# A mixer and expert layer on one core: order of the token tiles in the first phase, and the PSUM banks of its pooled and gate blocks

## The chip, the cores and the metric

One NeuronCore of a Trainium2 chip runs the whole program. The metric is the device time of one execution in microseconds (us). TensorE is called PE in rows, VectorE DVE, ScalarE ACT, GpSimd POOL; SP is the engine that issues most transfers.

## The reference

The layer takes 1024 latent tokens and 256 context tokens of width 1024. What the change touches is its head:

```python
sh1x, sc1x, g1x, ... = adaln(c, w_mod, b_mod)         # silu(c) @ w_mod + b_mod, split in six
ux = modulate(rms_norm(hx, norm1_g), sh1x, sc1x)      # 1024 tokens
uc = modulate(rms_norm(hc, norm1_g), sh1c, sc1c)      # 256 context tokens
zx = ux @ w_in                                        # w_in has 7680 columns
pooled_j = centred_pool_residual(zx[pool group j], window 2, 4, 8, 16) @ w_pool[j]
gates = sigmoid(zx[gate columns])
```

After it come a bidirectional gated recurrence over eight heads, a merge of both branches, an output projection, a mixture of 16 experts that choose their tokens, and a last norm. They are not touched.

## The kernel before

The program is six phases, one block of five instruction streams each: front, heads, merge, project, experts and final. All engines meet at the end of a phase. The change lies in `phase_front`, the first 253 us.

**Tokens.** Ten tiles of 128 tokens (eight latent, two context) are loaded in five pairs by SP (L222). For each pair ScalarE squares the two tiles with a running sum (L423), VectorE makes the mean (L493), GpSimd the root (`root`, L258), VectorE scales the two tiles in place (L498), and TensorE turns each by eight transposes into one of three PSUM tiles, `turned` = `ps_z[0]`, `ps_z[1]`, `ps_y` (`turn_x`, L328). From there one engine takes the turned tile into `ux`, channels on partitions (`take`): ScalarE the even tiles (L416), between the squares of later pairs; VectorE the odd ones (L488), ahead of the scales of each pair. Tile i needs tile i − 3 to have been taken.

**Parameters.** ScalarE issues the loads of the identity, the two conditioning vectors (L399, L400) and the parameter rows (L401 to L406), makes the sigmoid of the vectors (L409), waits for VectorE's small constants (L474 to L481), makes a second sigmoid for the lower bounds (L411), and only then squares. TensorE turns the parameter rows (L351) ahead of all tiles.

**Modulation.** Four chunks of 512 columns of `w_mod` are multiplied by the vectors into the bank `ps_row` (L340), copied out by VectorE (L505) and turned into columns in the bank `ps_col` (L347). The first chunk stands behind all tiles in TensorE's order. VectorE makes scales from the columns (L513, L517), ScalarE applies them to `ux` (L433), VectorE splits the result into a head and a tail of fewer bits (L524, L526).

**Blocks.** A block is 128 columns of `w_in` times 1024 tokens, as 48 matmuls of head and tail parts (`matmul3`, L86 to L88). Its weights are loaded by SP and split by GpSimd (`split`, L264 and L266), each split waiting until the block two before it is done. Four pooled blocks come first. The first two go together into `ps_z[0]` and `ps_z[1]`, the third and fourth into the same two, each as soon as VectorE has copied the block there before it into `colpad` (L545, counted by `v_taken`). VectorE then adds rows and columns of the grid (L553, L563), multiplies by inverse counts (L571) and subtracts (L576); TensorE multiplies the result by `w_pool` (`pool_product`, L319). Then come eleven gate blocks, ten of them in a hardware loop of five rounds, alternately in `ps_z[0]` and `ps_z[1]`, each emptied by a sigmoid on ScalarE (L453). The loop is entered behind

```python
for n in range(TOGETHER, NG):
    pe.wait_ge(v_taken, n - 1)
    project(n, n % 2)
    pool_product(n - 2)
pe.wait_ge(v_taken, NG)
```

Of the kernel before, what the change touches and what calls it, by code (L numbers as in the profile page):

```python
# [90 lines left out]
def phase_front(nc, dram, keep, ux, ux_head, ux_tail, first):  # L91
# [9 lines left out]
    TOGETHER = 2  # L101
    with ExitStack() as ctx:
# [42 lines left out]
        ps_row = psum("ps_row", [P, N512])  # L145
        ps_col = psum("ps_col", [P, N512])
        turned = [ps_z[0], ps_z[1], ps_y]

        s_param = sem("a_param_landed")
# [54 lines left out]
        @block.sync  # L204
        def _(sp):
            def load(n):

                done = s_raw2 if n == 2 else s_raw[n % 2]
                sp.dma_start(raw_of(n), w_in[:, :, P_OFF + n * P:P_OFF + (n + 1) * P]).then_inc(done, 16)

            def load_wmod(n):

                for h in range(2):
                    slot = (2 * n + h) % WSLOTS
                    if 2 * n + h >= WSLOTS:
                        sp.wait_ge(pe_mod, 2 * n + h - WSLOTS + 1)
                    src = wm_v[:, h * (KT // 2):(h + 1) * (KT // 2), CHUNKS[n] * N512:(CHUNKS[n] + 1) * N512]
                    sp.dma_start(wmod[:, slot, :, :], src).then_inc(s_wm[slot], 16)

            for b in range(PAIRS):  # L220
                src = dram["x"][0, 2 * b * P:2 * (b + 1) * P, :] if 2 * b < NT else dram["ctx"][0]
                sp.dma_start(xt[:, 2 * b:2 * b + 2, :], src.rearrange("(t p) d -> p t d", p=P)).then_inc(s_x[b], 16)  # L222
            load(0)
            load(1)
            for n in range(NMOD):
                load_wmod(n)
            load(2)
            sp.wait_ge(pool_tail, 2)
            load(3)
            sp.wait_ge(pe_turned, NMOD)  # L230
            sp.dma_start(wpool[:], dram["w_pool"].rearrange("a j ci co -> ci (a j) co")).then_inc(s_const, 16)
            sp.dma_start(icount[:], dram["icount"].broadcast_to([P, NG, T])).then_inc(s_const, 16)

            def load_gate(b, slot):
                at = GA_OFF + (NFILL + b) * P
                at = at if isinstance(b, int) else sp.snap(at)
                sp.wait_ge(pool_tail, NG + b - 1)
                sp.dma_start(w_raw[:, slot, :, :], w_in[:, :, bass.ds(at, P)]).then_inc(s_raw[slot], 16)

            with sp.Fori(0, NB // 2) as m:  # L240
                load_gate(2 * m, 0)
                load_gate(2 * m + 1, 1)
            load_gate(NB - 1, 0)
            sp.wait_ge(pool_tail, 3)
            for n in range(2):
                src = w_in[:, n * (KT // 2):(n + 1) * (KT // 2), BLOCKS[0]:BLOCKS[0] + P]
                sp.dma_start(first["raw"][:, n], src).then_inc(first["landed"][n], 16)
# [43 lines left out]
        def _(pe):  # L291
# [6 lines left out]
            def project(n, slot):  # L298

                pe.wait_ge(pool_tail, n + 1)  # L300
                for half in range(2):
                    for k in range(KT):
                        if isinstance(n, int) and n < NG:
                            last = products(n, k, half, ps_z[slot])
                        else:
                            last = matmul3(pe, ps_z[slot][:, half * N512:(half + 1) * N512],
                                           (w_head[:, slot, k, :], w_tail[:, slot, k, :]),
                                           (ux_head[:, k, half * N512:(half + 1) * N512], ux_tail[:, k, half * N512:(half + 1) * N512]),
                                           k == 0, k == KT - 1)
# [13 lines left out]
            def turn_x(i):  # L323
                pe.wait_ge(v_norm, i + 1)
                if i >= 3:
                    pe.wait_ge(v_xt if (i - 3) % 2 else act_xt, (i - 3) // 2 + 1)
# [23 lines left out]
            pe.wait_ge(s_param, 7 * 16)  # L350
            pe.transpose(ps_col[:, 0:N_PARAM], prow[0:N_PARAM, :], ident[0:N_PARAM, 0:N_PARAM]).then_inc(pe_cols, 1)  # L351
            for i in range(NX):
                turn_x(i)
            pe.wait_ge(v_set, 5)
# [20 lines left out]
            for n in range(TOGETHER, NG):  # L375
                pe.wait_ge(v_taken, n - 1)
                project(n, n % 2)
                pool_product(n - 2)
            pe.wait_ge(v_taken, NG)
            with pe.Fori(0, NB // 2) as m:  # L380
                for g in range(2):
                    pe.wait_ge(act_gate, 2 * m + g + 1)
                    project(NG + 2 * m + g, g)
# [3 lines left out]
            for half in range(2):  # L387
                for k in range(KT):
                    last = matmul3(pe, ps_z[0][:, half * N512:(half + 1) * N512], (w_head[:, 0, k, :], w_tail[:, 0, k, :]),
# [7 lines left out]
        def _(act):  # L397
            act.dma_start(ident[:], dram["ident"]).then_inc(s_param, 16)
            act.dma_start(cvec[:, 0, :], dram["c"].rearrange("a (p k) -> (a p) k", k=KT)).then_inc(s_cvec, 16)  # L399
            act.dma_start(cvec[:, 1, :], dram["c_ctx"].rearrange("(p k) -> p k", k=KT)).then_inc(s_cvec, 16)  # L400
# [9 lines left out]
            act.wait_ge(v_set, 6)  # L410
            act.activation(keep["lb"][:], lbd[:], ACT.Sigmoid).then_inc(act_lb, 1)  # L411

# [5 lines left out]
            for b in range(PAIRS):  # L418
# [5 lines left out]
                if b:  # L424
                    take(2 * (b - 1))
            take(NX - 2)
            act.wait_ge(act_xt, PAIRS)
            act.wait_ge(v_xt, PAIRS)
# [20 lines left out]
            def gate_block(m, g):  # L449
# [3 lines left out]
                act.activation(gate[:, g, :], ps_z[g][:], ACT.Sigmoid).then_inc(act_gate, 1)  # L453
# [14 lines left out]
        def _(v):  # L468
            for g in range(2):
                v.sem_inc(s_gate[g], 16)  # L470
            v.memset(ps_row[:], 0.0).then_inc(v_set, 1)
            v.wait_ge(act_cs, 1)
            for side in range(2):
                v.tensor_tensor(csil[:, :, side], cvec[:, side, :], csig[:, side, :], ALU.mult).then_inc(v_set, 1)  # L474
            v.wait_ge(s_param, 7 * 16)
            v.tensor_reduce(pick[:], ident[:].rearrange("p (g s) -> p s g", g=4)[:, 0:2, :], AX.X, ALU.add).then_inc(v_set, 1)
            v.wait_ge(pe_cols, 1)
            v.tensor_copy(cols[:, 0:N_PARAM], ps_col[:, 0:N_PARAM]).then_inc(v_set, 1)
            v.wait_ge(v_set, 5)
            lbl = cols[:, R_LB:N_PARAM].rearrange("p (a b m) -> p a b m", a=2, b=2)  # L480
            v.tensor_tensor(lbd[:], lbl[:, :, 0, :], lbl[:, :, 1, :], ALU.subtract).then_inc(v_set, 1)  # L481
            v.wait_ge(act_lb, 1)
            v.tensor_scalar(keep["olb"][:], keep["lb"][:], -1.0, 1.0, ALU.mult, ALU.add).then_inc(v_set, 1)
# [6 lines left out]
            for b in range(PAIRS):  # L490
# [3 lines left out]
                if b:  # L494
                    take(2 * b - 1)
# [3 lines left out]
            take(NX - 1)  # L499

            def take_rows(n):
# [3 lines left out]
                v.tensor_copy(mod_rows[:, n % 2, :], ps_row[:]).then_inc(v_rows, 1)  # L505
# [35 lines left out]
            v.wait_ge(s_const, 32)  # L541
            done = 0
            for j, w in enumerate(WINDOWS):
                v.wait_ge(pe_block, j + 1)
                v.tensor_copy(colpad[:, :, PAD:PAD + GRID_W], ps_z[j % 2][:].rearrange("p (r c) -> p r c", c=GRID_W)).then_inc(v_taken, 1)  # L545
# [23 lines left out]

                total = src[:, 0:ROWS, :].rearrange("p r c -> p (r c)")  # L570
# [1711 lines left out]
```

## Time and profile before

| | before |
|---|---|
| median of 3 runs | 2046.54 us (2046.49 to 2047.37) |
| profiled execution | 2043.88 us |
| span of its records | 2042.1 us |
| mean granted clock of TensorE in it | 0.951 |
| TensorE busy | 88% of the span |
| VectorE busy | 64% |
| ScalarE busy | 37% |
| GpSimd busy | 32% |

The span is what the records of the engines cover; the profiled execution's own time is 1.8 us more. The granted clock is a share of full speed, 2.4 GHz; 0.50 stands for the level of 1.2 GHz. In a timeline a row is an instruction or several merged ones, with its start, its duration, and in brackets how long the engine stood idle before and whose work released it.

### The profile page before, as it was taken

Reading aid. Unit: us, or ns where it says so; the run is one execution under the profiler, and the core shown is the slowest. Engines: PE = TensorE matmul, PEld = TensorE weight load, DVE = VectorE, ACT = ScalarE, POOL = GpSimd, SP = SyncE. Lnnn points to the kernel's source line nnn. Section 1 sums busy time; section 2 is a strip of 40 time slices with the busy share of each in tenths; the row PEclk is TensorE's granted clock in tenths of the full one; section 3 lists DMA queues with packets and bytes.
Section 4 is the critical chain, followed back from the end, with each engine's and each line's share of the span. In section 5 each row is a group of like instructions: output and inputs, shape, how many; then the busy total and the mean of one; then the engine's idle time right before and its main releaser. Section 6 shows DMA issues by size and latency. Waiting matters only on the chain. (4 is left out here: it accounts for less than half of the span.)

```text
span 2042.1 us, 28034 instructions
## 1 busy us (share of the span) xinstructions
PE 1801.0 (88%) x10467; PEld 1492.2 (73%) x10467; DVE 1306.7 (64%) x1416; ACT 755.7 (37%) x915; POOL 653.9 (32%) x389
## 2 busy tenths in 40 slices
PE   4979999999999999999977997971899999999992
PEld 3758777878787878878765875851788788787871
DVE  3770025474646556474626885386799999999984
ACT  3201102132222323132322003533577777777762
POOL 2333343152442424151524430005024243332423
PEclk8989989999999999999998998985899999999996
DMA  7312221010110101010108763324899999999995
GB/s 258 131 65 94 94 65 42 17 46 15 46 43 19 51 26 41 21 46 15 63 37 273 243 225 136 124 85 173 310 363 386 382 388 379 389 374 393 379 324 196
DMA packets 172988, 344.98 MB, mean 169 GB/s; under 512 B 9127, under 2 KB 99980, under 8 KB 172814
## 3 DMA queue, kind: packets, MB, share of 16 engines
q1 hardware_dynamic: 160692, 304.38, 40.9%
q0 software_dynamic: 4608, 16.78, 3.2%
q10 hardware_dynamic: 7642, 23.20, 3.1%
q8 instruction: 30, 0.49, 0.1%
q14 instruction: 16, 0.13, 0.0%
HBM read 308.68 MB, written 35.65 MB: 169 GB/s over the span
## 5 line engine op out<-in xcount | busy, mean ns | idle before, releaser
L2069 DVE TENSOR_TENSOR e_w_tail<-e_w_raw,e_w_head 128x2048 fp32r<-128x2048 f32 x122 | 272.5, 2286 | 8.7 <-ACT e_w_head L1982 8.7
L1982 ACT ACTIVATE e_w_head<-e_w_raw 128x2048 fp32r<-128x2048 f32 x128 | 236.3, 1903 | 16.0 <-DMA e_w_raw<-in_w_e_gate 8.6
L86 PE MATMUL h_ps_z<-ux_head,h_w_head 128*128 128x512 f32 (+1 forms) x560 | 209.6, 374 | 0.0
L88 PE MATMUL h_ps_z<-ux_head,h_w_tail 128*128 128x512 f32 (+1 forms) x560 | 204.8, 366 | 0.0
L87 PE MATMUL h_ps_z<-ux_tail,h_w_head 128*128 128x512 f32 (+1 forms) x560 | 204.8, 366 | 0.0
L1891 POOL TENSOR_TENSOR e_settled<-e_zero_u 128x1 uint32<-128x1 uint32 x16 | 122.6, 7665 | 234.1 <-DVE e_rows L2108 234.1
L86 PE MATMUL h_ps_z<-ux_head,first_head 128*128 128x512 f32 (+1 forms) x352 | 136.6, 388 | 19.4 <-POOL h_w_tail L751 14.5
L2074 DVE TENSOR_TENSOR e_w_tail<-e_w_raw,e_w_head 128x2048 fp32r<-128x2048 f32 x64 | 143.7, 2290 | 8.1 <-ACT e_w_head L1988 8.1
L749 POOL TENSOR_TENSOR h_w_head<-h_w_raw,h_zeros 128x512 fp32r<-128x512 f32 x54 | 58.5, 1083 | 257.4 <-PE h_ps_z L88 254.0
L88 PE MATMUL h_ps_z<-ux_head,first_tail 128*128 128x512 f32 (+1 forms) x352 | 132.5, 376 | 0.0
L87 PE MATMUL h_ps_z<-ux_tail,first_head 128*128 128x512 f32 (+1 forms) x352 | 132.4, 376 | 0.0
L86 PEld LDWEIGHTS h_ps_z<-ux_head,h_w_head 128*128 128x128 f32 x560 | 105.8, 189 | 18.4
L1988 ACT ACTIVATE e_w_head<-e_w_raw 128x2048 fp32r<-128x2048 f32 x64 | 118.6, 1905 | 0.2 <-DMA e_w_raw<-in_w_e_down 0.2
L88 PEld LDWEIGHTS h_ps_z<-ux_head,h_w_tail 128*128 128x128 f32 x560 | 105.7, 189 | 17.3
L985 ACT ACTIVATE h_stage<-h_k 128x1024 f32<-128x1024 f32 x56 | 64.4, 1151 | 144.7 <-DVE h_k L1109 116.0
L87 PEld LDWEIGHTS h_ps_z<-ux_tail,h_w_head 128*128 128x128 f32 x560 | 105.9, 189 | 15.8
L86 PE MATMUL e_ps_down<-e_w_head,e_h_head 128*128 128x512 f32 x256 | 103.4, 404 | 15.5 <-DVE e_w_tail L2074 15.5
L1109 DVE TENSOR_TENSOR h_k<-h_k,h_tot_even 128x1024 f32<-128x1024 f32 x32 | 57.3, 1791 | 84.9 <-PE h_ps_x L854 84.9
L86 PE MATMUL e_ps_gate<-e_w_head,e_x_head 128*128 128x512 f32 x256 | 103.0, 402 | 8.2 <-DVE e_w_tail L2069 4.2
L751 POOL TENSOR_TENSOR h_w_tail<-h_w_raw,h_w_head 128x512 fp32r<-128x512 f32 x54 | 107.6, 1992 | 4.2
L86 PE MATMUL b_ps_z<-ux_head,b_w_head 128*128 128x512 f32 x224 | 91.0, 406 | 15.2 <-DVE b_colpad L545 13.0
L87 PE MATMUL e_ps_gate<-e_w_tail,e_x_head 128*128 128x512 f32 x256 | 101.5, 397 | 0.0
(295 smaller groups left out, 4378.5 us busy)
## 6 DMA issues: line engine op xcount, KB each, us to landing
e_w_raw<-in_w_e_gate SPq DMA_DIRECT2D x64, 1024.0 KB, 9.5
e_w_raw<-in_w_e_up SPq DMA_DIRECT2D x64, 1024.0 KB, 7.1
e_w_raw<-in_w_e_down SPq DMA_DIRECT2D x64, 1024.0 KB, 6.8
m_w_mod<-in_w_mod SPq DMA_DIRECT2D x16, 1024.0 KB, 5.6
h_w_raw<-in_w_in SPq DMA_DIRECT2D x54, 256.0 KB, 2.9
first_raw<-in_w_in SPq DMA_DIRECT2D x36, 256.0 KB, 2.8
wmod<-in_w_mod SPq DMA_DIRECT2D x8, 1024.0 KB, 9.7
m_gate<-scr_gates SPq DMA_DIRECT2D x16, 512.0 KB, 4.5
```

What stands on the lines that cost most here:

```text
L86: pe.matmul(out, w[0], x[0], start=start, stop=False)
L87: pe.matmul(out, w[0], x[1], start=False, stop=False)
L88: return pe.matmul(out, w[1], x[0], start=False, stop=stop)
L749: pool.tensor_tensor(w_head[slot], w_raw[slot], zeros[:, 0:1].unsqueeze(2).broadcast_to([P, KT // 2, P]), ALU.add).then_inc(pool_w.sem, 1)
L751: pool.tensor_tensor(w_tail[slot], w_raw[slot], w_head[slot].bitcast(F32), ALU.subtract).then_inc(pool_w.sem, 1)
L985: act.activation(stage[:], pair_ap(k2, l, 0), ACT.Copy).then_inc(act_r.sem, 1)
L1109: v.tensor_tensor(pair_ap(k2, l, 0), pair_ap(k2, l, 0), total_ap(src, l, width, 0, 1, 0), ALU.mult).then_inc(v_r.sem, 1)
L1891: pool.tensor_tensor(settled[:, 1:2], zero_u[:], zero_u[:], ALU.add).then_inc(pool_out, 1)
L1982: act.activation(w_head[:, n % SPLIT], w_raw[:, n % RAW], ACT.Copy).then_inc(act_gu.sem, 1)
L1988: act.activation(w_head[:, (2 * NCH + c) % SPLIT], w_raw[:, (2 * NCH + c) % RAW], ACT.Copy).then_inc(act_d.sem, 1)
L2069: v.tensor_tensor(w_tail[:, n % SPLIT], w_raw[:, n % RAW], w_head[:, n % SPLIT].bitcast(F32), ALU.subtract).then_inc(v_gu.sem, 1)
L2074: v.tensor_tensor(w_tail[:, (2 * NCH + c) % SPLIT], w_raw[:, (2 * NCH + c) % RAW], w_head[:, (2 * NCH + c) % SPLIT].bitcast(F32), ALU.subt ...
```

## The change

- The loads of the two conditioning vectors go from ScalarE's queue to the head of SP's, in front of the tokens. The identity has a semaphore of its own, `s_ident`.
- ScalarE squares all ten tiles in one run, with the wait for the constants and the second small sigmoid behind the third pair. Then it takes tiles 5 to 9. VectorE takes tiles 0 to 4, two ahead of the scales of each pair. VectorE's constants come behind its second pair, its last small one behind all scales.
- TensorE turns the parameter rows behind tile 1.
- `ps_row` and `ps_col` become the two halves of one tensor `ps_w` of two banks. The third pooled block goes there without a wait for VectorE, the fourth into `ps_z[0]`, and the gate blocks alternate between `ps_z[1]` and `ps_w`; the wait for all four copies is replaced by one for two (even gates) or three (odd ones), inside the loop.
- VectorE waits for the inverse counts at its first multiplication by them.

```diff
...
     TOGETHER = 2
+    BY_ACT = 5
...
         ps_y = psum("b_ps_y", [P, T])
-        ps_row = psum("ps_row", [P, N512])
-        ps_col = psum("ps_col", [P, N512])
+        ps_w = psum("b_ps_w", [P, T])
+        ps_row, ps_col = ps_w[:, 0:N512], ps_w[:, N512:T]
+        pooled = [ps_z[0], ps_z[1], ps_w, ps_z[0]]
+        gated = [ps_z[1], ps_w]
...
+        s_ident = sem("a_ident_landed")
...
+            sp.dma_start(cvec[:, 0, :], dram["c"].rearrange("a (p k) -> (a p) k", k=KT)).then_inc(s_cvec, 16)
+            sp.dma_start(cvec[:, 1, :], dram["c_ctx"].rearrange("(p k) -> p k", k=KT)).then_inc(s_cvec, 16)
...
-            def project(n, slot):
+            def project(n, slot, out):
...
                         if isinstance(n, int) and n < NG:
-                            last = products(n, k, half, ps_z[slot])
+                            last = products(n, k, half, out)
                         else:
-                            last = matmul3(pe, ps_z[slot][:, half * N512:(half + 1) * N512],
+                            last = matmul3(pe, out[:, half * N512:(half + 1) * N512],
...
                 pe.wait_ge(v_norm, i + 1)
-                if i >= 3:
-                    pe.wait_ge(v_xt if (i - 3) % 2 else act_xt, (i - 3) // 2 + 1)
+                if 3 <= i < BY_ACT + 3:
+                    pe.wait_ge(v_xt, i - 2)
+                elif i >= BY_ACT + 3:
+                    pe.wait_ge(act_xt, i - BY_ACT - 2)
...
-            pe.wait_ge(s_param, 7 * 16)
-            pe.transpose(ps_col[:, 0:N_PARAM], prow[0:N_PARAM, :], ident[0:N_PARAM, 0:N_PARAM]).then_inc(pe_cols, 1)
+            pe.wait_ge(s_ident, 16)
...
                 turn_x(i)
+                if i == 1:
+                    pe.wait_ge(s_param, 6 * 16)
+                    pe.transpose(ps_col[:, 0:N_PARAM], prow[0:N_PARAM, :], ident[0:N_PARAM, 0:N_PARAM]).then_inc(pe_cols, 1)
...
             for n in range(TOGETHER, NG):
-                pe.wait_ge(v_taken, n - 1)
-                project(n, n % 2)
+                if n == 3:
+                    pe.wait_ge(v_taken, 1)
+                project(n, n % 2, pooled[n])
                 pool_product(n - 2)
-            pe.wait_ge(v_taken, NG)
...
                 for g in range(2):
+                    pe.wait_ge(v_taken, 2 + g)
                     pe.wait_ge(act_gate, 2 * m + g + 1)
-                    project(NG + 2 * m + g, g)
+                    project(NG + 2 * m + g, g, gated[g])
...
                 for k in range(KT):
-                    last = matmul3(pe, ps_z[0][:, half * N512:(half + 1) * N512], (w_head[:, 0, k, :], w_tail[:, 0, k, :]),
+                    last = matmul3(pe, gated[0][:, half * N512:(half + 1) * N512], (w_head[:, 0, k, :], w_tail[:, 0, k, :]),
...
         def _(act):
-            act.dma_start(ident[:], dram["ident"]).then_inc(s_param, 16)
-            act.dma_start(cvec[:, 0, :], dram["c"].rearrange("a (p k) -> (a p) k", k=KT)).then_inc(s_cvec, 16)
-            act.dma_start(cvec[:, 1, :], dram["c_ctx"].rearrange("(p k) -> p k", k=KT)).then_inc(s_cvec, 16)
+            act.dma_start(ident[:], dram["ident"]).then_inc(s_ident, 16)
...
             act.activation(csig[:], cvec[:], ACT.Sigmoid).then_inc(act_cs, 1)
-            act.wait_ge(v_set, 6)
-            act.activation(keep["lb"][:], lbd[:], ACT.Sigmoid).then_inc(act_lb, 1)
...
                     act.activation(junk[:], xt[:, i, :], ACT.Square, accum_out=ssum[:, i:i + 1]).then_inc(act_ss, 1)
-                if b:
-                    take(2 * (b - 1))
-            take(NX - 2)
-            act.wait_ge(act_xt, PAIRS)
-            act.wait_ge(v_xt, PAIRS)
+                if b == 2:
+                    act.wait_ge(v_set, 6)
+                    act.activation(keep["lb"][:], lbd[:], ACT.Sigmoid).then_inc(act_lb, 1)
+            for i in range(BY_ACT, NX):
+                take(i)
+            act.wait_ge(act_xt, NX - BY_ACT)
+            act.wait_ge(v_xt, BY_ACT)
...
                 act.wait_ge(s_gate[g], 16 * (m + 1))
-                act.activation(gate[:, g, :], ps_z[g][:], ACT.Sigmoid).then_inc(act_gate, 1)
+                act.activation(gate[:, g, :], gated[g][:], ACT.Sigmoid).then_inc(act_gate, 1)
...
                 v.sem_inc(s_gate[g], 16)
-            v.memset(ps_row[:], 0.0).then_inc(v_set, 1)
-            v.wait_ge(act_cs, 1)
-            for side in range(2):
-                v.tensor_tensor(csil[:, :, side], cvec[:, side, :], csig[:, side, :], ALU.mult).then_inc(v_set, 1)
-            v.wait_ge(s_param, 7 * 16)
-            v.tensor_reduce(pick[:], ident[:].rearrange("p (g s) -> p s g", g=4)[:, 0:2, :], AX.X, ALU.add).then_inc(v_set, 1)
-            v.wait_ge(pe_cols, 1)
-            v.tensor_copy(cols[:, 0:N_PARAM], ps_col[:, 0:N_PARAM]).then_inc(v_set, 1)
-            v.wait_ge(v_set, 5)
-            lbl = cols[:, R_LB:N_PARAM].rearrange("p (a b m) -> p a b m", a=2, b=2)
-            v.tensor_tensor(lbd[:], lbl[:, :, 0, :], lbl[:, :, 1, :], ALU.subtract).then_inc(v_set, 1)
-            v.wait_ge(act_lb, 1)
-            v.tensor_scalar(keep["olb"][:], keep["lb"][:], -1.0, 1.0, ALU.mult, ALU.add).then_inc(v_set, 1)
+            v.memset(ps_row, 0.0).then_inc(v_set, 1)
+            def constants():
+                v.wait_ge(act_cs, 1)
+                for side in range(2):
+                    v.tensor_tensor(csil[:, :, side], cvec[:, side, :], csig[:, side, :], ALU.mult).then_inc(v_set, 1)
+                v.wait_ge(s_ident, 16)
+                v.tensor_reduce(pick[:], ident[:].rearrange("p (g s) -> p s g", g=4)[:, 0:2, :], AX.X, ALU.add).then_inc(v_set, 1)
+                v.wait_ge(pe_cols, 1)
+                v.tensor_copy(cols[:, 0:N_PARAM], ps_col[:, 0:N_PARAM]).then_inc(v_set, 1)
+                v.wait_ge(v_set, 5)
+                lbl = cols[:, R_LB:N_PARAM].rearrange("p (a b m) -> p a b m", a=2, b=2)
+                v.tensor_tensor(lbd[:], lbl[:, :, 0, :], lbl[:, :, 1, :], ALU.subtract).then_inc(v_set, 1)
...
                 if b:
-                    take(2 * b - 1)
+                    for i in (2 * b - 2, 2 * b - 1):
+                        if i < BY_ACT:
+                            take(i)
...
                     v.tensor_scalar(xt[:, i, :], xt[:, i, :], rstd[:, i:i + 1], None, ALU.mult).then_inc(v_norm, 1)
-            take(NX - 1)
+                if b == 1:
+                    constants()
+            v.wait_ge(act_lb, 1)
+            v.tensor_scalar(keep["olb"][:], keep["lb"][:], -1.0, 1.0, ALU.mult, ALU.add).then_inc(v_set, 1)
...
                     v.wait_ge(pe_turned, n - 1)
-                v.tensor_copy(mod_rows[:, n % 2, :], ps_row[:]).then_inc(v_rows, 1)
+                v.tensor_copy(mod_rows[:, n % 2, :], ps_row).then_inc(v_rows, 1)
...
             v.wait_ge(pool_zero, 4)
-            v.wait_ge(s_const, 32)
...
                 v.wait_ge(pe_block, j + 1)
-                v.tensor_copy(colpad[:, :, PAD:PAD + GRID_W], ps_z[j % 2][:].rearrange("p (r c) -> p r c", c=GRID_W)).then_inc(v_taken, 1)
+                v.tensor_copy(colpad[:, :, PAD:PAD + GRID_W], pooled[j][:].rearrange("p (r c) -> p r c", c=GRID_W)).then_inc(v_taken, 1)
...
+                if j == 0:
+                    v.wait_ge(s_const, 32)
...
```

## Rows read from the trace of the kernel before

**Rows 1.** The page's table of busy time: us, share of the span, instructions
```profile
PE 1801.0 (88%) x10467; PEld 1492.2 (73%) x10467; DVE 1306.7 (64%) x1416; ACT 755.7 (37%) x915; POOL 653.9 (32%) x389
```

**Rows 2.** Timeline of VectorE, 0 to 72 us: start, duration, what, idle before and releaser
```profile
12.01 0.27 DVE L478 COPY cols<-ps_col 128x101 f32<-128x101 f32 x1 [0.32 <-PE ps_col L351]
...
16.04 1.42 DVE L498 TENSOR_SCALAR xt<-xt,rstd 128x1024 f32<-128x1024 f32 x2 [0.89 <-POOL rstd L258]
...
20.56 1.23 DVE L488 COPY ux<-b_ps_z 128x1024 f32<-128x1024 f32 x1 [2.99 <-PE b_ps_z L328]
21.71 1.41 DVE L498 TENSOR_SCALAR xt<-xt,rstd 128x1024 f32<-128x1024 f32 x2
...
35.83 3.90 DVE L498 TENSOR_SCALAR xt<-xt,rstd 128x1024 f32<-128x1024 f32 x2
```

**Rows 3.** One line's instructions, L222, the loads of the tokens
```profile
L222 SPq DMA_DIRECT2D xt<-in_x x4: 444/458/684, 0.8 to 2.3; - x4
...
DMA to landing us min/median/max: 5.2/9.7/13.7
```

**Rows 4.** Windows: busy time and count by engine, granted clock, DMA share, GB/s
```profile
31.00:32.00 1.00, 0.87 (x4) 0.87 (x5) 0.82 (x3) 0.00 (x0) 0.10 (x1) 0.50 0.00 0
123.00:126.00 3.00, 3.00 (x9) 2.32 (x8) 2.93 (x3) 0.00 (x0) 0.00 (x0) 0.50 0.00 0
```

**Rows 5.** Timeline of TensorE, 0 to 60 us
```profile
16.85 3.68 PE L328 MATMUL b_ps_z<-ident,xt 128*128 128x128 f32 x16 [4.88 <-DVE xt L498]
...
39.78 1.75 PE L328 MATMUL b_ps_z<-ident,xt 128*128 128x128 f32 x8 [0.56 <-DVE xt L498]
41.46 1.90 PE L340 MATMUL ps_row<-wmod,csil 128*2 128x512 f32 x16
```

**Rows 6.** Timeline of TensorE, 83 to 128 us
```profile
83.70 0.50 PE L86 MATMUL b_ps_z<-ux_head,first_head 128*128 128x512 f32 x1
...
94.73 1.88 PE L319 MATMUL b_ps_y<-b_resid,b_wpool 128*128 128x512 f32 x4
96.05 0.79 PE L86 MATMUL b_ps_z<-ux_head,b_w_head 128*128 128x512 f32 x1
...
98.52 0.39 PE L86 MATMUL b_ps_z<-ux_head,b_w_head 128*128 128x512 f32 x1
...
107.45 1.88 PE L319 MATMUL b_ps_y<-b_resid,b_wpool 128*128 128x512 f32 x4
122.35 0.79 PE L86 MATMUL b_ps_z<-ux_head,b_w_head 128*128 128x512 f32 x1 [13.02 <-DVE b_colpad L545]
...
126.35 0.47 PE L86 MATMUL b_ps_z<-ux_head,b_w_head 128*128 128x512 f32 x1
```

**Rows 7.** Timeline of ScalarE, 0 to 70 us
```profile
1.25 0.49 ACTq L399 DMA_DIRECT2D cvec<-in_c  x1
...
12.63 1.04 ACT L423 ACTIVATE junk<-xt 128x1024 f32<-128x1024 f32 x1
...
15.04 1.06 ACT L423 ACTIVATE junk<-xt 128x1024 f32<-128x1024 f32 x1
```

**Rows 8.** Timeline of GpSimd, 0 to 70 us
```profile
32.56 1.90 POOL L264 TENSOR_TENSOR b_w_head<-b_w_raw,b_zero 128x1024 fp32r<-128x1024 f32 x1
34.53 2.34 POOL L266 TENSOR_TENSOR b_w_tail<-b_w_raw,b_w_head 128x1024 fp32r<-128x1024 f32 x1
```

**Rows 9.** Timeline of VectorE, 80 to 140 us
```profile
92.37 1.23 DVE L545 COPY b_colpad<-b_ps_z 128x1024 f32<-128x1024 f32 x1
...
105.02 1.23 DVE L545 COPY b_colpad<-b_ps_z 128x1024 f32<-128x1024 f32 x1
```

**Rows 10.** Timeline of GpSimd, 80 to 140 us
```profile
110.76 3.20 POOL L266 TENSOR_TENSOR b_w_tail<-b_w_raw,b_w_head 128x1024 fp32r<-128x1024 f32 x1
```

**Rows 11.** Timeline of ScalarE, 140 to 160 us
```profile
146.54 1.02 ACT L453 ACTIVATE b_gate<-b_ps_z 128x1024 f32<-128x1024 f32 x1 [9.88 <-PE b_ps_z L88]
...
157.62 1.02 ACT L453 ACTIVATE b_gate<-b_ps_z 128x1024 f32<-128x1024 f32 x1 [10.05 <-PE b_ps_z L88]
```

## The prediction, made before the change was run

> **What bounds the kernel now.** I read the profile's first table, then the timeline engine by engine over the first 260 us, because every edit lies in the first phase. TensorE is busy 1801 of 2042 us [rows 1], so time is won only where it stands idle or runs at the half clock and nothing later is tied to an absolute time. Two such places are touched.
>
> The first is the tile stage. VectorE's steps for the token pairs begin at 16.04, 21.71 and 35.83 us [rows 2]: each turns a pair into normalised tiles, but waits in between to take a tile out of PSUM, and ScalarE puts a take between its pairs of squares. The data is not the reason. The five loads of tokens landed after 5.2 us at the earliest and 13.7 at the latest [rows 3], that is at about 6.0 us for the first (issued at 0.8) and 16.7 us for the last (issued at 3.0, some 0.7 behind the row's last start), one each 2.7 us; at 31 to 32 us the DMA engines moved nothing [rows 4]. The modulation's matmuls, which need the last tile's transposes behind them on TensorE, start at 41.46 us [rows 5], though their first weights had landed before 31 us.
>
> The second place is the third and fourth pooled block. TensorE ends its work at about 109 us and waits 13.02 us for VectorE's copy of the fourth block, only then the first gate block starts, at 122.35 us [rows 6]. Its first nine matmuls take 4.00 us (to 126.35); the granted clock of that stretch is 0.50, which is the level of 1.2 GHz [rows 4].
>
> **The tile stage after the change.** The two loads of the conditioning vectors go from ScalarE's queue to the head of SP's. Two issues there cost about 1.0 us (one of them took ScalarE 0.49 us [rows 7]), so I put all five loads of tokens 1.0 us later: 7.0, 9.7, 12.4, 15.0 and 17.7 us. Bounds: 0 (these small loads were among the same traffic before) and +5.2 us, had the tokens to wait for one whole landing (the shortest of [rows 3]); I take 1.0, nearest to the issue row, since nothing waits for them to land. The Trainium skill, page "DMA: Bandwidth & Descriptors", section "Anatomy of one DMA — SWDGE (gpsimd) path", gives a fixed cost of about 2.0 us for each DMA of that path; were that served one after another, the tokens would come 4 us late and the gain would be 3 us less than my sum. Its section "Queues, rings and completion order" says that descriptors are consumed in ring order with no barrier between data, which speaks for 1.0; no row before shows vectors ahead of tokens.
>
> On ScalarE the parameter loads move up by 1.0 us. The sigmoid of the vectors, formerly with nothing to do but wait, ends before 7.0. Squares: 2.4 us a pair (12.63 to 15.04, rows 7), so pair 0 from 7.1 to 9.5 us, where before they waited until 12.63 behind the second small sigmoid, and this one for the parameters. Pairs 1 and 2 follow their loads, to 12.2 and 14.9 us. Then ScalarE waits for the constants. Queued behind that wait are four squares; VectorE waits for them, at its third and fourth mean.
>
> VectorE and TensorE from 9.5 us, on spacings of [rows 2, 5]:
> - mean 9.55, scale at +1.06 (0.17 for itself and the 0.89 of wait in row 16.04): 10.6. Transposes 0.81 us behind it (16.04 to 16.85): 11.4. The sixteen took 3.68 us: 15.05 us. VectorE takes tiles 0 and 1 behind them, to 16.25.
> - scales 2 and 3, 1.41 us (row 21.71): 17.65. Constants, now here: 0.25 for two products, 0.17, then 0.27 (row 12.01) and 0.17 and gaps, 1.0 us in all: 18.6. Their parameters were there by 12.0 us before; now TensorE turns them behind tile 1, at 15.5. ScalarE's sigmoid follows at 18.7 and its last four squares end at 23.7, in time for both means (22.4 and 25.6).
> - mean 0.17 and two takes at 1.2 (row 20.56): 21.1. Scales: 22.5. Mean; take of tile 4, whose transposes start at 21.9 and last 1.1 to 1.75 us: 24.2 to 24.9. Scales: 25.6 to 26.3. Mean and root (1.06): 26.6 to 27.3.
> - Now the cover goes away: GpSimd starts on the weights the moment the last root is done (step from 32.56) [rows 8]. Before, the last two scales began at 35.83 under this work and took 3.90 us where 1.41 is usual: the first could run once a GpSimd step ended at 36.87 (34.53 + 2.34), the second one step later, so that the transposes of tile 9 start at 39.78 [rows 5, 8]. So each scale goes in between GpSimd's steps. After the change: step 26.5 to 28.4, scale to 28.95, step (2.4) to 31.35, scale to 31.85; a cold take of tile 4 makes it 32.55. Transposes and start of the modulation +1.78: 33.6 to 34.3, middle 34.0.
>
> Gain 41.46 − 34.0 = **7.5 us**. The modulation has its weights: the loads went on to about 31 us before, 32 now. Its later loads are released by its own matmuls, the pooled products by the modulation, the gathering of constants for the pooling (now awaited only at the first multiplication) lands long before 75 us: all that moves with it. What moves off the last takes costs nothing, ScalarE takes tiles 5 to 9 while VectorE waits for GpSimd. The small VectorE operation for the lower bounds may wait for a GpSimd step until 33.9, covered by the modulation, whose first rows come at 35.9. Bounds: 3.3 us (loads 5.2 us later instead of 1.0) to 11 us (VectorE's scale comes ahead of GpSimd's first step, 2.2 us; quicker first transposes, 1.7).
>
> **The pooled and gate blocks.** The third block no longer waits for a copy (it starts at 83.70 [rows 6], 0.44 us behind the matmul before it, where 0.23 is the pace): **0.2 us**. Blocks 3 and 4 and their small products stay as they are: the product of block 2's pooling needs VectorE's result at about 105.0 (its next copy starts at 105.02 [rows 9]), and is issued at 107.45: 2.4 us of margin, unmoved. The first gate block writes into banks freed by the second copy (from 92.37, rows 9), and starts behind the product: 1.32 us after it (94.73 to 96.05), so at 108.77 instead of 122.35: **13.6 us**. Its first nine matmuls take 2.47 us (96.05 to 98.52) instead of 4.00 (122.35 to 126.35): **1.5 us**. The second gate block needs the third copy, at 106.3, and TensorE comes at 119.8: 13 us of cover. Its weights end at 113.96 (110.76 + 3.20) [rows 10]. Those of the third gate block were made when VectorE's pooling was nearly over, now they fall under it, from 120 us; I price them at 6.3 us as twice the row's 3.20, so 126.3, where TensorE wants them at 131: covered. VectorE's pooling still ends 100 us before its last product is used.
>
> Entering the loop was hidden by the 13 us. No row shows it on TensorE; the loop's own return costs 0.1 us (146.54 to 157.62 is 11.08 [rows 11]; 48 matmuls at 0.229 make 10.98, the pace being 39 in 98.52 to 107.45). Bounds 0 and 0.4 (four returns), I take 0.2. The third wait in each block of the loop is for something long done; bound 0 to 0.1 us (a return) a block, taken as 0, as the blocks run without a gap.
>
> **Sum**: 7.5 + 0.2 + 13.6 + 1.5 − 0.2 = 22.6 us. The profiled execution took 2043.88 us (span 2042.1), 2.66 less than the median 2046.54; its successor should be near 2021.3. On the median: 2046.54 − 22.6 = **2023.9 us**.
>
> **Rivals.**
> 1. *The tile stage keeps its time.* The loads come up to 5.2 us late, or the squares behind the constants hold VectorE's fourth mean. For it: VectorE's chain is one row of waits, and ScalarE now stops for it. Against: 1.1 us of slack there. Only the second place counts: 2046.5 − 15.1 = 2031.4, with 3.3 us of the first 2028.1. Chance 0.18.
> 2. *VectorE gets in ahead of GpSimd and the clock stays high*, gain 11 instead of 7.5: 2020.4. Against: GpSimd's root and first step stand back to back. Chance 0.09.
> 3. *The change does not do what it says*: the wait for the copy stays, in the gate that uses the modulation's banks. Against: that gate waits for the third copy at 106.3. Price: only 7.7 us are left, 2038.8. Chance 0.02.
> 4. *Slower.* The clock takes it back: a TensorE without its pauses is granted less later. The mean granted clock is 0.951; 1801 us of work cost more than the 22.6 gained once it falls by 1.3%, below 0.939, and at 0.93 the time would be 2046.5 − 22.6 + 41 = 2065. Against: the gate blocks ran one behind the other at the quick pace throughout (rows 11). Chance 0.03.
> My forecast has the other 0.68.
>
> **Range.** The first place gives 3.3 to 11, the second 14 to 15.5, and the three runs lie within 0.9 us: 2018 to 2031 holds the forecast, the second rival and most of the first. About 0.2% (4 us) is what a measurement can tell from no change: faster 0.95, within it 0.02, slower 0.03.
>
> **What would show it.** Squares from 7 us; ten scales ended by 32 us with the last two longer than 1.4 us together; modulation at 34 us; no wait of TensorE for the pooling's copy; first gate block 1.3 us behind the second pooled product, at a granted clock of 1.00; the next phase at 253 − 22.6 = 230.5 us. I am wrong if the modulation starts after 37 us or before 31, if the first gate block waits for weights or a copy, or if the phases behind change length by more than 3 us.

## The result, and the profile after

The changed kernel took 2017.91 us (median of four runs, 2016.79 to 2020.13) against 2046.66: 28.8 us less, ratio 0.9868, 95% interval 0.9855 to 0.9880. Measured twice more it gave 0.9869 (0.9852 to 0.9885) and 0.9883 (0.9864 to 0.9901). The prediction was 2023.9 us, 22.6 less, with 2018 to 2031 as its range: the sign and the two places were right, and the size was 6 us short. The first median stands at the lower edge of the range, 0.09 us under the 2018; the two later ones, 2018.76 and 2019.71 us, stand just inside it.

Where the time went, by phases (each begins with SP's first transfer of its own), in the three profiles of either kernel:

| us | first phase | heads | merge | project, experts | final | span |
|---|---|---|---|---|---|---|
| before | 253.0 | 818.2 | 162.5 | 783.7 | 24.8 | 2042.1 |
| before, 2nd | 257.0 | 818.4 | 163.0 | 785.8 | 24.8 | 2049.0 |
| before, 3rd | 256.3 | 815.5 | 162.7 | 783.2 | 24.8 | 2042.5 |
| changed | 228.4 | 814.0 | 163.0 | 784.9 | 24.5 | 2014.8 |
| changed, 2nd | 232.8 | 814.2 | 162.0 | 783.2 | 24.5 | 2016.8 |
| changed, 3rd | 231.1 | 813.9 | 163.3 | 782.8 | 24.6 | 2015.6 |

The first phase is 24.7 us shorter on the mean, and the heads phase 3.3 us, though no instruction of it was changed. The phases behind it give 0.8 us together, no more than two profiles of one kernel differ by.

**Tile stage.** ScalarE's timeline, start, duration, what:

```profile
7.00 1.06 ACT L429 ACTIVATE junk<-xt 128x1024 f32<-128x1024 f32 x1 [1.33 <-DMA xt<-in_x]
...
9.60 1.06 ACT L429 ACTIVATE junk<-xt 128x1024 f32<-128x1024 f32 x1 [0.27 <-DMA xt<-in_x]
...
18.20 0.22 ACT L432 ACTIVATE lb<-lbd 128x16 f32<-128x16 f32 x1 [3.70 <-DVE lbd L490]
18.32 1.04 ACT L429 ACTIVATE junk<-xt 128x1024 f32<-128x1024 f32 x1
```

The squares start with their data, and the lower bounds' sigmoid stands behind the sixth. VectorE:

```profile
10.42 1.42 DVE L507 TENSOR_SCALAR xt<-xt,rstd 128x1024 f32<-128x1024 f32 x2 [0.89 <-POOL rstd L264]
...
18.15 1.22 DVE L495 COPY ux<-b_ps_y 128x1024 f32<-128x1024 f32 x1
...
22.34 1.22 DVE L495 COPY ux<-b_ps_z 128x1024 f32<-128x1024 f32 x1 [0.45 <-PE b_ps_z L336]
...
25.78 5.14 DVE L507 TENSOR_SCALAR xt<-xt,rstd 128x1024 f32<-128x1024 f32 x2 [0.81 <-POOL rstd L264]
30.83 1.86 DVE L511 TENSOR_SCALAR olb<-lb 128x16 f32<-128x16 f32 x1
```

GpSimd:

```profile
25.71 1.90 POOL L270 TENSOR_TENSOR b_w_head<-b_w_raw,b_zero 128x1024 fp32r<-128x1024 f32 x1
27.68 2.68 POOL L272 TENSOR_TENSOR b_w_tail<-b_w_raw,b_w_head 128x1024 fp32r<-128x1024 f32 x1
```

TensorE:

```profile
11.32 3.65 PE L336 MATMUL b_ps_z<-ident,xt 128*128 128x128 f32 x16 [11.32 <-DVE xt L507]
...
22.14 1.85 PE L336 MATMUL b_ps_y<-ident,xt 128*128 128x128 f32 x8
...
28.21 1.09 PE L336 MATMUL b_ps_y<-ident,xt 128*128 128x128 f32 x8 [1.33 <-DVE xt L507]
30.97 1.09 PE L336 MATMUL b_ps_z<-ident,xt 128*128 128x128 f32 x8 [1.67 <-DVE xt L507]
31.99 1.90 PE L348 MATMUL b_ps_w<-wmod,csil 128*2 128x512 f32 x16
```

To be read against [rows 2, 5, 7, 8]. The constants took 0.7 us (17.47 to the take at 18.15). The last two scales, begun at 25.78 just behind GpSimd's step at 25.71, took 5.14 us for the 1.41 of an undisturbed pair, as each waits for the end of a step; the small operation at 30.83 took 1.86 for the same reason. The last tile's transposes took 1.09 us where they had 1.75 before. The modulation starts at 31.99, not 41.46.

**Pooled and gate blocks.** TensorE, VectorE, GpSimd and ScalarE in turn:

```profile
98.03 1.88 PE L325 MATMUL b_ps_y<-b_resid,b_wpool 128*128 128x512 f32 x4
99.34 0.80 PE L86 MATMUL b_ps_z<-ux_head,b_w_head 128*128 128x512 f32 x1
99.98 0.40 PE L87 MATMUL b_ps_z<-ux_tail,b_w_head 128*128 128x512 f32 x1
```

```profile
83.27 1.22 DVE L556 COPY b_colpad<-b_ps_z 128x1024 f32<-128x1024 f32 x1
...
95.91 1.22 DVE L556 COPY b_colpad<-b_ps_w 128x1024 f32<-128x1024 f32 x1
...
111.74 1.22 DVE L556 COPY b_colpad<-b_ps_z 128x1024 f32<-128x1024 f32 x1
...
123.20 8.74 DVE L574 TENSOR_TENSOR b_rowsum<-b_rowsum 128x1792 f32<-128x1792 f32 x3
```

```profile
113.53 3.50 POOL L272 TENSOR_TENSOR b_w_tail<-b_w_raw,b_w_head 128x1024 fp32r<-128x1024 f32 x1
...
125.00 4.07 POOL L272 TENSOR_TENSOR b_w_tail<-b_w_raw,b_w_head 128x1024 fp32r<-128x1024 f32 x1
```

```profile
111.03 1.03 ACT L461 ACTIVATE b_gate<-b_ps_z 128x1024 f32<-128x1024 f32 x1 [9.97 <-PE b_ps_z L88]
...
121.93 1.03 ACT L461 ACTIVATE b_gate<-b_ps_w 128x1024 f32<-128x1024 f32 x1 [9.88 <-PE b_ps_w L88]
```

Where the rows before have 13.02 us of idle time and nine matmuls in 4.00 us [rows 6], the first gate block now starts 1.31 us behind the product, 12.4 us ahead of the fourth copy (111.74), and its matmuls come at the quick pace. GpSimd's splits and VectorE's pooling disturb each other more than before (4.07 us for a tail that took 2.4 undisturbed, 8.74 us for three sums that took 5.08), and no gate block waits for either.

**Heads.** TensorE has a pause of 3.00 us some 45 us into this phase in every profile. First the kernel before, its timeline and a window (the granted clock is the third number from the end of the row):

```profile
298.12 0.77 PE L86 MATMUL h_ps_z<-ux_head,first_head 128*128 128x512 f32 x1 [3.00 <-POOL h_w_tail L751]
298.68 0.63 PE L87 MATMUL h_ps_z<-ux_tail,first_head 128*128 128x512 f32 x1
```

```profile
299.00:301.00 2.00, 2.00 (x6) 1.52 (x6) 2.00 (x2) 0.00 (x0) 1.92 (x2) 0.50 0.45 131
```

Then the changed kernel:

```profile
272.93 0.47 PE L86 MATMUL h_ps_z<-ux_head,first_head 128*128 128x512 f32 x1 [3.00 <-POOL h_w_tail L764]
273.24 0.40 PE L87 MATMUL h_ps_z<-ux_tail,first_head 128*128 128x512 f32 x1
```

```profile
274.40:276.40 2.00, 2.00 (x10) 1.68 (x9) 2.00 (x2) 0.00 (x0) 2.00 (x1) 1.00 0.38 112
```

The wait is the same, for the same weights. But in the kernel before the clock had fallen to 0.50 behind it, and twelve matmuls came every 0.43 us; in the changed kernel they came every 0.23. From the first matmul behind the pause to the fortieth after it the kernel before took 11.9, 12.0 and 10.8 us in its three profiles, the changed one 9.2 in each: 2.4 of the 3.3 us. The other 0.9 us lie in the last part of the phase, 90.9 us in each profile of before and 89.9 in each of the changed kernel; but two of the variants below, the banks alone and the three edits together, took 90.9 there too, so the change alone does not account for it.

### The profile page after: what moved, and what is told of

Same layout as the page of the kernel before. It is cut to its first block and busy times, and to the rows that moved or that the text cites. A ratio compares the mean times of both kernels' runs of the same rounds, so it can differ in the third digit from the quotient of the medians.

```text
span 2014.8 us, 28040 instructions
## 1 busy us (share of the span) xinstructions
PE 1797.3 (89%) x10467; PEld 1489.8 (74%) x10467; DVE 1314.9 (65%) x1416; ACT 755.4 (37%) x915; POOL 656.6 (33%) x389
## 5 line engine op out<-in xcount | busy, mean ns | idle before, releaser
L87 PEld LDWEIGHTS h_ps_z<-ux_tail,h_w_head 128*128 128x128 f32 x560 | 105.7, 189 | 15.7
L88 PE MATMUL e_ps_gate<-e_w_head,e_x_tail 128*128 128x512 f32 x256 | 101.2, 395 | 0.0
```

The costliest lines, as they stand in the source:

```text
L87: pe.matmul(out, w[0], x[1], start=False, stop=False)
L88: return pe.matmul(out, w[1], x[0], start=False, stop=stop)
```

## The experiments

**The changed kernel again** (no edit).

> The changed kernel once more. Theory A: the first phase is 24.6 us shorter every time (228.4 us), and the other 2.7 us of the profiled pair (span 2042.1 to 2014.8) are the luck of where TensorE's clock stands after a 3.00 us pause some 45 us into the heads phase: it fell to 0.50 for 7 us in the kernel before and stayed at 1.00 in the changed one. Then the first phase is again 228.4 +- 0.5 us, the heads phase is anything from 813 to 819 us, and the ratio to before lies at 0.986 to 0.988 with single runs up to 3 us apart. Theory B: the heads phase gains 4.2 us for good, because of what the change does: 814 us again, with the clock at 1.00 behind that pause.

Ratio 0.9869, runs 3.3 us apart; heads 814.2 us. But the first phase took 232.8 us, not 228.4, so theory A's 228.4 +- 0.5 missed. The modulation began at 33.45, 1.5 us later, as the transposes of the third and fourth tile ran at the slow pace (1.97 and 1.88 us for 1.10 and 1.04). Another 3.0 us went between the modulation's last rows and the first pooled copy, 24.0 us instead of 21.0. There VectorE rounds a stretch of `ux` to its head (L536) while GpSimd clears two buffers (L280, L281). In the first profile:

```profile
55.90 1.51 DVE L536 CAST ux_head<-ux 128x1280 fp32r<-128x1280 f32 x1
59.00 0.51 PE L86 MATMUL b_ps_z<-ux_head,b_w_head 128*128 128x512 f32 x1 [1.99 <-DVE ux_tail L538]
```

and in this one:

```profile
57.38 3.25 DVE L536 CAST ux_head<-ux 128x1280 fp32r<-128x1280 f32 x1
62.22 0.80 PE L86 MATMUL b_ps_z<-ux_head,b_w_head 128*128 128x512 f32 x1 [3.73 <-DVE ux_tail L538]
```

That operation took 3.25 us and TensorE waited 3.73 for what follows it, in this profile alone of all fourteen here (1.51 and 1.99 or 2.00 in the others): 1.7 of the 3.0 us. The rest is the clock behind that wait: still 0.50 from 66 to 68 us, where the first profile had 1.00 from 64 on. So the first profile's modulation was early, and this one's way to the first copy unusually slow. The run decides nothing on theory B.

**Each half alone.** For the tiles, in the changed kernel:

```diff
-        pooled = [ps_z[0], ps_z[1], ps_w, ps_z[0]]
-        gated = [ps_z[1], ps_w]
+        pooled = [ps_z[0], ps_z[1], ps_z[0], ps_z[1]]
+        gated = [ps_z[0], ps_z[1]]
...
-                if n == 3:
-                    pe.wait_ge(v_taken, 1)
+                pe.wait_ge(v_taken, n - 1)
...
+            pe.wait_ge(v_taken, NG)
             with pe.Fori(0, NB // 2) as m:
                 for g in range(2):
-                    pe.wait_ge(v_taken, 2 + g)
```

> Only the token tiles, squares, constants and the move of the vectors' loads; pooled and gate blocks keep their two banks pairs and the wait for all four copies. Theory A (the two parts add): the modulation starts at 32.0 us, TensorE waits 13.0 us for the fourth copy, first phase 253.0 - 9.3 = 243.7 us, time 9 to 12 us under before (2034.5 to 2037.5). Rival C (the parts overlap, VectorE's pooling is pushed by the tiles): first phase longer than 245 us.

2034.16 us, ratio 0.9951 (0.9938 to 0.9965), which is 10 us of 2045.5. TensorE waited 13.05 us for the fourth copy:

```profile
115.48 0.79 PE L86 MATMUL b_ps_z<-ux_head,b_w_head 128*128 128x512 f32 x1 [13.05 <-DVE b_colpad L555]
```

The first phase took 248.3 us, 4.6 more than expected: 1.6 us is a later modulation (33.61), 0.6 us the way from there to the first copy, 0.5 us the way from that copy to the first gate's sigmoid, and 1.9 us lie behind it in the gate blocks, whose matmuls came every 0.233 us instead of 0.229 at a granted clock of 1.00. This last has no explanation here, and no other profile shows it. So rival C's number came (over 245 us), but not its mechanism: VectorE's pooling kept its length (the fourth copy 38.35 us behind the first, 38.36 in the kernel before). What each of the edits in this half gives was not separated, beyond the two that have their own runs below.

For the banks, in the kernel before, the lines of the diff on `ps_w`, `pooled`, `gated`, `project` and `v_taken`, and nothing else:

> Only the third pooled block and the gates in the modulation's banks; tiles as before. Theory A: the modulation starts at 41.5 us, no wait for the fourth copy, first gate block 1.3 us behind the second pooled product, first phase 253.0 - 15.3 = 237.7 us, time 14 to 18 us under before (2028.5 to 2032.5). Rival C: the gain of the whole needed both, and this one gives less than 13 us.

2029.06 us, ratio 0.9923 (0.9907 to 0.9938), which is 15.7 us; the first gate block came at once, and the first phase took 240.3 us, 2.6 more than expected, 2.0 of them a later modulation (43.46). The halves make 0.9951 × 0.9923 = 0.9874, the whole 0.9869: within their intervals they add, and rival C falls.

**The wait kept, the banks too**: in the changed kernel

```diff
-                    pe.wait_ge(v_taken, 2 + g)
+                    pe.wait_ge(v_taken, NG)
```

> The changed kernel with every gate block waiting for all four copies. The third block still goes into the modulation's banks without a wait. Theory A: those banks give nothing by themselves (0.2 us), the whole gain of the second part is the first gate's missing wait: TensorE waits 13 us again, with nine matmuls at the half clock behind it, and the first phase is 15 us longer than the changed kernel's, 243 to 248 us. Rival: the third block's own start gives a few us, and the first phase is 240 us or less.

TensorE's only long wait there:

```profile
114.66 0.79 PE L86 MATMUL b_ps_z<-ux_head,b_w_head 128*128 128x512 f32 x1 [13.21 <-DVE b_colpad L556]
```

One execution took 2035.90 us. First phase 245.5 us, 14.7 above the changed kernel's mean. So the extra banks are worth only what they free: the gate's wait.

**GpSimd's split behind the scales**, in the changed kernel:

```diff
+            pool.wait_ge(v_norm, NX)
             split(0, raw_of(0), head_of(0), tail_of(0), s_raw[0], 16)
```

> The changed kernel, with GpSimd's first weight split waiting until all ten tiles are scaled. Theory D: the last two scales take 5.14 us instead of 1.41 only because GpSimd's steps hold something that VectorE's scale needs; then they take 1.4 us, the last transposes start at 27.3 instead of 31.0 and the modulation at 28.3 instead of 32.0; GpSimd's four steps end near 36 us, still ahead of the first block. The modulation's weights may then be late (they landed up to 32 us), so 2 to 3.7 us less than the changed kernel. Rival E: the scales are slow for another reason (a transfer into SBUF, or ScalarE's takes): they stay at 5 us, and the delayed split costs up to 2 us.

VectorE, then TensorE:

```profile
27.14 1.42 DVE L508 TENSOR_SCALAR xt<-xt,rstd 128x1024 f32<-128x1024 f32 x2 [0.81 <-POOL rstd L264]
28.47 0.17 DVE L512 TENSOR_SCALAR olb<-lb 128x16 f32<-128x16 f32 x1
```

```profile
28.88 1.04 PE L337 MATMUL b_ps_z<-ident,xt 128*128 128x128 f32 x8
29.84 1.90 PE L349 MATMUL b_ps_w<-wmod,csil 128*2 128x512 f32 x16
```

1.42 us instead of 5.14: theory D stands, rival E falls. The modulation starts at 29.84, 3.6 us before that of the changed kernel on the same chip; 1.5 us behind the expected 28.3, as VectorE had waited 1.32 us for the fifth tile's transposes at the half clock. 2015.68 us against 2018.76, ratios 0.9851 and 0.9869, whose intervals overlap: in the profile it is plain, in the time it is likely. The Trainium skill, page "SBUF — State Buffer", section "Who interferes with whom", has this as an exclusive lock on a shared pair of ports, held for a whole instruction by whichever of VectorE's two-port operations and GpSimd came first; both traces agree.

**The vectors' loads back on ScalarE's queue**, in the changed kernel:

```diff
-            sp.dma_start(cvec[:, 0, :], ...)
-            sp.dma_start(cvec[:, 1, :], ...)
...
             act.dma_start(ident[:], dram["ident"]).then_inc(s_ident, 16)
+            act.dma_start(cvec[:, 0, :], ...)
+            act.dma_start(cvec[:, 1, :], ...)
```

> The changed kernel with the two loads of the conditioning vectors back on ScalarE's queue, behind the identity. By the prediction's term the tokens are then issued 0.9 us sooner, but the sigmoid of the vectors, ahead of all squares on ScalarE, waits for vectors that travel among tokens: they landed 7.2 us after issue in the kernel before, at 8.96. So the squares start near 9 us instead of 7.0, and the tile stage is 1 to 2 us longer: modulation at 33.5 to 35. Rival: the vectors at the head of SP's queue only held the tokens back; then the squares start at 6.1 and all comes 0.9 us earlier.

ScalarE:

```profile
8.98 0.21 ACT L418 ACTIVATE csig<-cvec 128x16 f32<-128x16 f32 x1 [2.45 <-DMA cvec<-in_c_ctx]
9.10 1.04 ACT L429 ACTIVATE junk<-xt 128x1024 f32<-128x1024 f32 x1
```

The sigmoid waits for the vectors until 8.98 and the squares start at 9.10 instead of 7.00; the modulation at 34.40. So that small move is worth 2.1 us at the squares. At the modulation the 34.40 stands beside 31.99, 33.45 and 34.19 of the changed kernel, and the one execution took 2015.38 us, no more than the changed kernel does: in the whole time no run shows the gain. In the changed kernel the tokens are issued 0.9 us later and land as quickly as before: from the issue at 1.67 to the square at 7.00 it is 5.3 us.

**No stop in the squares**, in the changed kernel:

```diff
-                if b == 2:
+                if b == PAIRS - 1:
                     act.wait_ge(v_set, 6)
```

> The changed kernel with ScalarE's wait for the constants and its second small sigmoid behind all ten squares instead of behind the sixth. By the prediction the four squares that wait have 1.1 us of slack to VectorE's fourth mean, so nothing on VectorE moves: squares end 3.7 us sooner, the last scales and the modulation start within 0.3 us of the changed kernel's, apart from what the clock does to the transposes. Rival 1 of the prediction (that wait sets the stage): 1 us or more sooner.

ScalarE's last square, and VectorE's last scales:

```profile
18.65 1.06 ACT L429 ACTIVATE junk<-xt 128x1024 f32<-128x1024 f32 x1
```

```profile
25.86 5.14 DVE L507 TENSOR_SCALAR xt<-xt,rstd 128x1024 f32<-128x1024 f32 x2 [0.81 <-POOL rstd L264]
```

The last square starts 3.25 us sooner and VectorE not at all (25.86 against 25.78): the slack was there, and of the prediction's rival 1 the part on this stop falls. The squares gained 3.25 us and not the expected 3.7, as the last pair then waited for its data.

**The kernel before, twice more.**

> The kernel before, profiled again. In the first profile its heads phase took 818.2 us, with the clock at 0.50 for 7 us behind a 3.00 us pause of TensorE; the changed kernel, and each half of the change, took 813.2 to 814.9 with the clock at 1.00 there. Theory A (luck of each execution): the heads phase of this profile may come out at 813 to 816 us with the clock at 1.00 behind that pause, from the same kernel. Theory B (the change does it for good): 818 us and 0.50 again.

> The same as the run before it, a third profile of the kernel before: theory A expects heads phases that differ by up to 5 us among the three profiles, and a first phase of 253 +- 3 us; theory B expects three within 1 us of 818.

One execution each, 2050.82 and 2044.35 us. The first phases took 257.0 and 256.3 us, the heads phases 818.4 and 815.5, with the clock at 0.50 behind the pause in both. So neither theory's numbers came in full: the clock fell again, which speaks for B, but the third heads phase is not within 1 us of 818, as its fall was shorter (seven matmuls 0.43 us apart).

**And with two squares more:**

```diff
+            act.wait_ge(s_x[0], 16)
+            for extra in range(2):
+                act.wait_ge(act_cs, 1 + extra)
+                act.activation(junk[:], xt[:, extra, :], ACT.Square).then_inc(act_cs, 1)
+            act.wait_ge(act_cs, 3)
             for b in range(PAIRS):
```

> The kernel before with two more squares on ScalarE ahead of the first pair, their result unused. The tile stage hangs on ScalarE's first squares: everything comes 2.4 us later, the modulation at 43.9, first phase 255 to 260 us. For the heads phase: if its clock depends on where in time it starts, the 0.50 behind the 3.00 us pause may be gone with this shift (813 to 815 us); if the kernel before has it whatever the start, it stays (815.5 to 818.5 us, as in its three profiles).

One execution took 2047.63 us. The modulation came at 44.83, 2.4 us behind the mean of before, the first phase took 257.1 us. The clock had fallen behind the pause of the heads phase in all three profiles of the kernel before (818.2, 818.4, 815.5 us), in this one (816.6) and in the one that keeps the wait (817.4). It had not in the other nine: the changed kernel three times, both halves alone, and the four variants of the changed kernel without the wait (813.2 to 814.9 us). What separates them in the traces, seen only with all of them at hand, is when the first matmul behind the pause starts, counted from the phase's start: 43.91 to 44.90 us in the nine; 43.68, or 45.11 to 45.22, in the five. That time goes with how far into the phase the half clock at its entry reached. So theory B in its plain form (whatever the change does, it does for good) is not borne out: the tiles alone had no fall and the tiles with the banks but with the wait had one. Theory A's plain luck is weak, too, with five falls in six profiles that have TensorE's long wait in the first phase and none in eight without. Why the clock falls behind the same pause in some profiles and not in others, and what sets its state at the entry, stays open.

**Three edits together**: the split behind the scales, the stop behind the squares, and `BY_ACT = 4`.

> The changed kernel with GpSimd's split behind all scales, ScalarE's stop behind all squares, and tile 4 given to ScalarE (VectorE takes tiles 0 to 3). Theory D: the scales of the fourth pair follow at once on the third's mean and root, so the last scales start near 25 us instead of 25.8 to 27.2 and take 1.4 us; the modulation could start at 27.5, but its third and fourth weight slots land only at 28 to 31 us, so its second chunk waits. 2 to 5 us less than the changed kernel (ratio to before 0.984 to 0.986). Rival: the time then hangs on those weights and on the clock, and nothing beyond the 3 us of the split alone is left.

TensorE:

```profile
27.31 1.04 PE L337 MATMUL b_ps_z<-ident,xt 128*128 128x128 f32 x8
28.28 1.90 PE L349 MATMUL b_ps_w<-wmod,csil 128*2 128x512 f32 x16
30.99 1.90 PE L349 MATMUL b_ps_w<-wmod,csil 128*2 128x512 f32 x16 [0.81 <-DVE mod_rows L518]
...
35.92 1.89 PE L349 MATMUL b_ps_w<-wmod,csil 128*2 128x512 f32 x8 [1.15 <-DMA wmod<-in_w_mod]
```

2014.73 us beside 2019.71 of the changed kernel on the same chip, ratios 0.9856 (0.9839 to 0.9872) and 0.9883 (0.9864 to 0.9901): 5.0 us lower by the medians, with intervals that overlap a little. Against the split alone (0.9851) the ratio shows nothing more, which is what the rival expected; only the profile does, with a first phase of 225.1 us for 227.2. The last tiles' transposes follow each other without a gap, and the modulation starts at 28.28. Its second chunk had been expected to wait for weights and did not; its third did, for loads that the first chunk's matmuls release.

> The changed kernel once more, beside the next one on the same chip: first phase 228 to 233 us, heads 813.5 to 814.5 us, ratio to before 0.986 to 0.988.

First phase 231.1, heads 813.9 us, as expected; the ratio, 0.9883, came out just above the expected 0.986 to 0.988.

## Why the prediction was right, and where it was short

- **Loads and squares**: 7.0 and 9.5 us predicted, 7.00 and 9.36 measured. The term of 1.0 us for the queue was right (0.9). The 4 us that the prediction worked out from the Trainium skill, page "DMA: Bandwidth & Descriptors", section "Anatomy of one DMA — SWDGE (gpsimd) path", did not come.
- **VectorE's chain to the last scales**: 26.6 to 27.3 predicted; 25.8, 27.2 and 27.1 measured. The constants were over-priced, 0.7 us for 1.0.
- **GpSimd among the scales**: 5.25 us predicted from the start of the first of the last scales to the end of the second, 5.14 measured; with the split moved away it is 1.42.
- **The modulation**: 34.0 predicted; 31.99, 33.45 and 34.19 measured. In two of three the last transposes ran in 1.09 us, not 1.75. The gain was set against one profile of before (41.46), and the others gave 44.48 and 41.44: 9.2 us on the means where the term said 7.5. This term was mis-sized.
- **Third block, first gate, loop entry**: 15.1 us predicted. From the first pooled copy to the first gate's sigmoid it was 53.2, 53.4 and 53.6 us before and 37.7 in each of the changed: 15.7. The start behind the product (1.31 us) is as before, so the loop's entry cost nothing, and the 0.2 for it is a third of what this sum was short; the rest is spread over the blocks in tenths.
- **The phases behind do not change**: this step failed. The heads phase was 3.3 us shorter on the means, 4.2 in the first pair. 2.4 of the 3.3 us stand behind one pause of 3.00 us, where TensorE's clock held and had fallen before; the other 0.9, and why the clock held, stay open. For the forecast these 3.3 us were luck. The prediction named a change of over 3 us there as a sign that it was wrong, and that sign came. So of the 6.2 us by which the forecast was short, 3.3 are this step, 1.7 the modulation's start and 0.6 the blocks; the sign, the two places and the mechanism of the wait are what it had right.
- **Slower by the clock** (rival 4): the opposite came, the mean granted clock rose from 0.951 to 0.956.

## What to carry to other kernels

Trace what a wait protects: here a 13 us wait for a copy needed no faster copy, only two banks that another stage had left. When a stage moves earlier, ask what starts just behind it on GpSimd, and put that behind the last VectorE operation that the critical path needs. And an estimate to 1 us needs more than one profile of before: the same kernel's first phase differed by 4 us among three.

## What the runs showed of the hardware that was not expected

Behind one and the same pause of 3.00 us TensorE lost 1.6 or 2.8 us to the half clock in 5 of 14 profiles and nothing in 9; in the phase's own time the pause ended some tenths of a microsecond apart in the two groups. The first sixteen transposes came every 0.23 us at a granted clock given as 1.00, later ones every 0.12 us at the same value. One profile had all its gate matmuls 2% further apart than the rest, at the same granted clock. And one operation of VectorE beside GpSimd's clears took 1.51 us in thirteen profiles and 3.25 in one.
